# Mixture of experts on one core: trios of experts in two array passes, 11 units in place of 13, and weight buffers dealt by their last use

## What was changed

Thirteen units become eleven, in the order `SSPABABABPS`. S is one expert with up to 128 rows (three of them), P a pair with 64 rows each (two). A and B together hold three experts: A has the first with up to 96 rows and the first 32 rows of the shared one; B has the third with up to 96 rows and the last 32 rows of the shared one, so the shared expert's matrices are used in two units. The 96 rows of a matmul are cut into a piece of 64 columns and one of 32, so that a unit A or B has three matmuls where an S has one. A buffer that holds a shared expert's matrix is given back in B. Each load now takes the buffer whose last use comes first in the order of TensorE's steps, worked out when the program is built. An expert's rank by tokens sets its rows: the first three 128, the next six 96, the last seven 64. Additions of rows are 19 in a layer, where 16 were; row numbers beyond the 520 tokens, which stood for empty rows and went to spare rows in DRAM, are now skipped by a bounds check.

```diff
@@ -54,10 +54,11 @@
 RSQRT_SEED = 0x5F3759DF
 SLOTS = 6
 SLOTS_MOE = 9
-SINGLES = 10
-UNITS = SINGLES + (EXPERTS - SINGLES) // 2
-HALF = P // 2
-PAIRED = (2, 6, 11)
+KINDS = "SSPABABABPS"
+UNITS = len(KINDS)
+SINGLES = KINDS.count("S")
+WIDE = KINDS.count("A") + KINDS.count("B")
+HALF, QUARTER = P // 2, P // 4
 FIXED = 2
 ABSENT = 1025.0
 LISTS = UNITS + FIXED
@@ -71,44 +72,90 @@
 BIG = 3.0e38
 
 
+def segments():
+
+    one, wide, small, q, shared, out, ranks = 0, SINGLES, SINGLES + WIDE, 0, None, [], {}
+    for kind in KINDS:
+        if kind == "S":
+            out.append([(q, slice(0, P), 0)])
+            ranks[q], one, q = one, one + 1, q + 1
+        elif kind == "P":
+            out.append([(q, slice(0, HALF), HALF), (q + 1, slice(HALF, P), HALF)])
+            ranks[q], ranks[q + 1], small, q = small, small + 1, small + 2, q + 2
+        elif kind == "A":
+            shared = q + 1
+            out.append([(q, slice(0, P - QUARTER), QUARTER), (shared, slice(P - QUARTER, P), HALF)])
+            ranks[q], ranks[shared], wide, small, q = wide, small, wide + 1, small + 1, q + 2
+        else:
+            out.append([(q, slice(0, P - QUARTER), QUARTER), (shared, slice(P - QUARTER, P), P - QUARTER)])
+            ranks[q], wide, q = wide, wide + 1, q + 1
+    return out, [ranks[q] for q in range(EXPERTS)]
+
+
+SEGMENTS, RANK_AT = segments()
+ADDS = sum(len(parts) for parts in SEGMENTS)
+
+
 def places_of(u):
 
-    q = u + sum(1 for pair in PAIRED if pair < u)
-    return [q, q + 1] if u in PAIRED else [q]
-
-
-def ranks_in_sequence():
-
-    one, two, out = 0, SINGLES, []
+    return [q for q, rows, first in SEGMENTS[u]]
+
+
+def last_unit_of(q):
+
+    return max(u for u in range(UNITS) if q in places_of(u))
+
+
+def pieces_of(u):
+
+    out = []
+    for q, rows, first in SEGMENTS[u]:
+        cuts = [rows] if rows.stop - rows.start != P - QUARTER else [slice(0, HALF), slice(HALF, P - QUARTER)]
+        out += [(q, cut, cut is cuts[-1] and u == last_unit_of(q)) for cut in cuts]
+    return out
+
+
+def loads_in_order():
+
+    out = []
     for u in range(UNITS):
-        if u in PAIRED:
-            out += [two, two + 1]
-            two += 2
-        else:
-            out.append(one)
-            one += 1
+        new = [q for q in places_of(u) if not any(q in places_of(v) for v in range(u))]
+        out += [(q, j) for js in ((0, 1), (2,)) for q in new for j in js]
     return out
 
 
-def loads_in_order():
-
-    return [(q, j) for u in range(UNITS) for js in ((0, 1), (2,)) for q in places_of(u) for j in js]
+def slot_plan():
+
+    steps = [(0, 0), (0, 1)]
+    for u in range(UNITS):
+        steps += [(u + 1, 0), (u + 1, 1)] * (u + 1 < UNITS) + [(u, 2)]
+    last_use = [-1] * SLOTS_MOE
+    count = [1] * SLOTS + [0] * (SLOTS_MOE - SLOTS)
+    slot, load = {}, {}
+    for q, j in loads_in_order():
+        s = last_use.index(min(last_use))
+        slot[q, j], load[q, j] = s, count[s]
+        count[s] += 1
+        last_use[s] = steps.index((last_unit_of(q), j))
+    return slot, load, count, last_use
+
+
+SLOT, LOAD, LOADS, LAST_USE = slot_plan()
 
 
 def slot_of(q, j):
 
-    return loads_in_order().index((q, j)) % SLOTS_MOE
+    return SLOT[q, j]
 
 
 def load_of(q, j):
 
-    n = loads_in_order().index((q, j))
-    return n // SLOTS_MOE + (1 if n % SLOTS_MOE < SLOTS else 0)
+    return LOAD[q, j]
 
 
 def loads_of(s):
 
-    return sum(1 for q, j in loads_in_order() if slot_of(q, j) == s) + (1 if s < SLOTS else 0)
+    return LOADS[s]
 
 
 def const_layout():
...
@@ -468,13 +514,9 @@
         def cols(t):
             return slice(t * P, t * P + rows_of[t])
 
-        def halves_of(u):
-
-            return [slice(0, HALF), slice(HALF, P)] if u in PAIRED else [slice(0, P)]
-
         def adds_before(l, u):
 
-            return 16 * (1 + l * EXPERTS + places_of(u)[0])
+            return 16 * (1 + l * ADDS + sum(len(parts) for parts in SEGMENTS[:u]))
 
         def rows_at(t, j):
 
@@ -620,7 +662,7 @@
                     unit(weights[j][bass.ds(l * EXPERTS + expert[q], 1)], s, load_of(q, j), l)
 
                 if l + 1 < DEPTH:
-                    for s in (3, 4, 5):
+                    for s in sorted((3, 4, 5), key=lambda s: LAST_USE[s]):
                         layer_weights(s, l + 1)
                     sp.wait_ge(ht_ps, l * UNITS + UNITS)
                     sp.sem_inc(tick, 1)
@@ -1000,9 +1042,8 @@
 
                     pe.wait_ge(hot_ok, l * LISTS + FIXED + u + 1)
                     for t in range(TILES):
-                        for rows in halves_of(u):
-                            mm = pe.matmul(bank[0][rows, u * PAY:(u + 1) * PAY], hot[:, u % 2, t, rows], pay[:, t, :],
-                                           start=(t == 0), stop=(t == TILES - 1))
+                        mm = pe.matmul(bank[0][:, u * PAY:(u + 1) * PAY], hot[:, u % 2, t, :], pay[:, t, :],
+                                       start=(t == 0), stop=(t == TILES - 1))
                     mm.then_inc(idx_ps, 1)
 
                 def gathered(u):
@@ -1029,11 +1070,11 @@
                         for q in places_of(u):
                             landed(q, j)
                     for k in ks:
-                        for q, rows in zip(places_of(u), halves_of(u)):
+                        for q, rows, frees in pieces_of(u):
                             s = slot_of(q, j)
                             mm = pe.matmul(bank[2 + 2 * b + j][rows, :], xe_t[:, b, k, rows],
                                            slots[s][:, k * F:(k + 1) * F], start=(k == 0), stop=(k == KC - 1))
-                            if k == KC - 1:
+                            if k == KC - 1 and frees:
                                 mm.then_inc(slot_used[s], 1)
                     if ks[-1] == KC - 1:
                         pe.matmul(bank[7][0:1, 0:1], ones[:, 0:1], ones[:, 0:1], start=True, stop=True)\
@@ -1056,12 +1097,12 @@
                     pe.wait_ge(y_ok, l * 2 * UNITS + u * 2 + 1)
                     for k in ks:
                         for j in range(2):
-                            for q, rows in zip(places_of(u), halves_of(u)):
+                            for q, rows, frees in pieces_of(u):
                                 s = slot_of(q, 2)
                                 mm = pe.matmul(bank[j][rows, :], hid_t[:, b, k, rows],
                                                slots[s][:, k * D + j * F:k * D + (j + 1) * F],
                                                start=(k == 0), stop=(k == FC - 1))
-                                if k == FC - 1 and j == 1:
+                                if k == FC - 1 and j == 1 and frees:
                                     mm.then_inc(slot_used[s], 1)
                     if ks[-1] == FC - 1:
                         pe.matmul(bank[2 + 2 * b][0:1, 0:1], ones[:, 0:1], ones[:, 0:1], start=True, stop=True)\
@@ -1421,13 +1462,14 @@
                 def add_rows(e):
                     b = e % 2
                     pool.wait_ge(y_ok, l * 2 * UNITS + 2 * e + 3)
-                    for i, rows in enumerate(halves_of(e)):
+                    for i, (q, rows, first) in enumerate(SEGMENTS[e]):
                         pool.wait_ge(y_add, adds_before(l, e) + 16 * i)
                         pool.sem_inc(tick, 1)
                         n, at = (P, UNITS + 1 + e) if i else (rows.stop, e)
                         pool.indirect_dma_start(out=x_rows[:, :],
                                                 out_offset=bass.IndirectOffsetOnAxis(ap=rows_g[0:n, at:at + 1], axis=0),
-                                                in_=ye[0:n, b, :], in_offset=None, compute_op=ALU.add)\
+                                                in_=ye[0:n, b, :], in_offset=None, bounds_check=TOK - 1,
+                                                oob_is_err=False, compute_op=ALU.add)\
                             .then_inc(y_add, 16)
 
                 gather(0)
...
@@ -1947,12 +1990,15 @@
                 v.tensor_reduce(ranks[:, 1, :], rival, AX, ALU.add)
                 v.drain()
                 tt(place, across(1), cs("rank_at").unsqueeze(2).to_broadcast([P, EXPERTS, EXPERTS]), ALU.is_equal)
-                v.tensor_scalar(ranks[:, 2, :], ranks[:, 1, :], SINGLES - 0.5, float(HALF), ALU.is_gt, ALU.mult)
+                v.tensor_scalar(ranks[:, 2, :], ranks[:, 1, :], SINGLES - 0.5, None, ALU.is_gt)
                 tt(t16[4], t16[1], ranks[:, 1, :].unsqueeze(1).to_broadcast([P, TILES, EXPERTS]), ALU.mult)
                 v.drain()
                 tt(rival, place, iota_e.unsqueeze(1).to_broadcast([P, EXPERTS, EXPERTS]), ALU.mult)
-                tt(key[:, :, :], key[:, :, :], ranks[:, 2, :].unsqueeze(1).to_broadcast([P, TILES, EXPERTS]), ALU.add)
-                v.drain()
+                v.scalar_tensor_tensor(ranks[:, 2, :], ranks[:, 1, :], SINGLES + WIDE - 0.5, ranks[:, 2, :],
+                                       ALU.is_gt, ALU.add)
+                v.drain()
```

(42 more changed lines are left out.)

## What the kernel has to compute

```python
def hier_moe(h, w_rg, w_re, w_gate, w_up, w_down):
    B, T, D = h.shape                                   # D 1024, D_EXPERT 512, 16 experts
    x = h.reshape(B * T, D)
    gp = jax.nn.softmax((x @ w_rg).astype(jnp.float32), axis=-1)
    g_idx = jnp.argmax(gp, axis=-1)
    g_w = jnp.max(gp, axis=-1)
    el = (x @ w_re).astype(jnp.float32).reshape(-1, N_GROUPS, EXP_PER_GROUP)
    el = jnp.take_along_axis(el, g_idx[:, None, None], axis=1)[:, 0]
    tv, ti = lax.top_k(el, TOP_K)
    tw = jax.nn.softmax(tv, axis=-1) * g_w[:, None]
    eidx = g_idx[:, None] * EXP_PER_GROUP + ti
    gates = jnp.sum(jax.nn.one_hot(eidx, N_EXPERTS, dtype=jnp.float32) * tw[..., None], axis=1)
    hg = jnp.einsum('nd,edf->nef', x, w_gate)
    hu = jnp.einsum('nd,edf->nef', x, w_up)
    act = jax.nn.silu(hg) * hu * gates[..., None].astype(x.dtype)
    y = jnp.einsum('nef,efd->nd', act, w_down)
    return y.reshape(B, T, D)
```

## The kernel as it stood

| | |
|---|---|
| time, median of 3 runs | 1464.99 us (1463.94 to 1467.67) |
| the profiled execution: its own time, and its span | 1467.32 us, 1465.5 us |
| TensorE matmul (PE) busy | 1283.6 us, 88% of the span |
| VectorE (DVE) busy | 601.9 us, 41% |
| ScalarE (ACT) busy | 267.2 us, 18% |
| GpSimd (POOL) busy | 150.9 us, 10% |
| gate and up matmuls (L1034), into two kinds of banks | 163.0 + 145.0 us |
| down matmuls (L1061), buffers in the ring, and in feat | 126.9 + 56.9 us |
| chain that ended last | PE 61%, DVE 23%, DVEq 5%, issue 4%, DMA 4% |
| HBM read, written | 296.94 MB, 31.78 MB |

### One profiled run, no edit

The page is one execution under the profiler, slowest core; times in us unless marked ns, Lnnn a source line. Parts: engine busy times, 40 slices in busy tenths (PEclk is TensorE's granted clock), DMA queues, the critical chain, the costliest instruction groups (busy, mean ns, idle before and its releaser), DMA issues.

```text
span 1465.5 us, 15293 instructions
## 1 busy us (share of the span) xinstructions
PE 1283.6 (88%) x4590; PEld 607.9 (41%) x4590; DVE 601.9 (41%) x1242; ACT 267.2 (18%) x1106; POOL 150.9 (10%) x79
## 2 busy tenths in 40 slices
PE   4999976899489999999568999778994999999993
PEld 3434444445244444444133444444452444444441
DVE  4668976632561110111047699766316411111100
ACT  2004543220100000000010237423211000000000
POOL 0002420000000111100100033200000011101101
PEclk9989996799789999999869899958996999999997
DMA  9503431483385999999880035215924669999973
GB/s 298 221 1 110 144 108 58 136 303 151 109 316 191 341 385 372 392 385 315 268 254 0 1 110 173 80 57 158 358 103 147 250 216 377 388 376 378 383 256 94
DMA packets 104463, 321.04 MB, mean 219 GB/s; under 512 B 10824, under 2 KB 11394, under 8 KB 104316
## 3 DMA queue, kind: packets, MB, share of 16 engines
q1 hardware_dynamic: 90880, 281.10, 51.9%
q0 software_dynamic: 8000, 24.26, 7.3%
q10 hardware_dynamic: 5500, 14.67, 2.6%
HBM read 296.94 MB, written 31.78 MB: 224 GB/s over the span
## 4 chain that ended last, share of the span: by engine, by line
PE 61%; DVE 23%; DVEq 5%; issue 4%; DMA 4%; SPq 1%; ACT 1%; POOLq 0%; POOL 0%; ACTq 0%
PE pair L1034 14%; PE pair L1061 11%; PE bank L1034 10%; PE pair L940 8%; DVE bank L1582 6%; DVE conv L1568 5%; PE pair L699 4%; PE bank L659 4%; DMA x_rows<-qk_t,rows_g 2%; DVE ring L1467 2%; DVE u_t L1467 1%; PE pair L813 1%; DVE sc_dec L1645 1%; PE bank L880 1%; PE pair L816 1%
## 5 line engine op out<-in xcount | busy, mean ns | idle before, releaser
L1034 PE MATMUL pair<-ring,probs 128*128 128x512 f32 (+1 forms) x384 | 163.0, 611 | 1.9 <-DVE probs L1467 1.9
L1467 DVE TENSOR_TENSOR probs<-bank,vec_g 128x512 f32<-128x512 f32 x52 | 33.5, 685 | 301.2 <-PE bank L659 301.2
L1034 PE MATMUL bank<-ring,probs 128*128 128x512 f32 (+1 forms) x352 | 145.0, 606 | 0.0
L740 PE MATMUL pair<-ring,feat 128*128 128x512 f32 (+1 forms) x320 | 139.6, 625 | 1.6 <-ACT v_rows L1207 1.6
L1061 PE MATMUL pair<-ring,v_rows 128*128 128x512 f32 (+1 forms) x320 | 126.9, 594 | 1.9 <-DVE qk_t L2028 1.9
L699 PE MATMUL pair<-feat,ring 128*128 128x512 f32 x256 | 118.8, 627 | 9.0 <-DVE u_t L1467 8.0
L1401 POOL TENSOR_TENSOR w_last<-x 128x2048 f32<-128x2048 f32 x16 | 72.3, 4528 | 324.3 <-DMA x<-q_scr 248.1
L1428 POOL DMA_INDIRECT x_rows<-qk_t,rows_g x32 | 49.6, 1550 | 507.9 <-DVE qk_t L2028 433.8
L1568 DVE SCALAR_TENSOR_TENSOR conv<-u_t,conv_w,conv 128x512 f32<-128x512 f32 x120 | 90.2, 751 | 16.5 <-issue 12.3
L1582 DVE SCALAR_TENSOR_TENSOR bank<-u_t,conv_w,bank 128x512 f32<-128x512 f32 x116 | 87.6, 755 | 9.5 <-issue 0.9
L1034 PEld LDWEIGHTS pair<-ring,probs 128*128 128x128 f32 (+1 forms) x384 | 60.8, 176 | 68.0 <-issue 67.7
(11 more groups left out here) (274 smaller groups left out, 1586.9 us busy)
## 6 DMA issues: line engine op xcount, KB each, us to landing
ring<-in_w_gate SPq DMA_DIRECT2D x24, 2048.0 KB, 20.9
ring<-in_w_up SPq DMA_DIRECT2D x22, 2048.0 KB, 21.7
ring<-in_w_down SPq DMA_DIRECT2D x20, 2048.0 KB, 12.0
ring<-in_w_in SPq DMA_DIRECT2D x10, 2048.0 KB, 14.7
x<-in_cache_k SPq DMA_DIRECT2D x64, 256.0 KB, 3.3
x<-in_cache_v SPq DMA_DIRECT2D x64, 256.0 KB, 2.9
feat<-in_w_down SPq DMA_DIRECT2D x8, 2048.0 KB, 21.3
w_last<-in_w_gate SPq DMA_DIRECT2D x6, 2048.0 KB, 16.5
```

The source lines that it names most:

```text
L740: mm = pe.matmul(dst[j][rows_at(t, j), :], feat[:, k, cols(t)], ring[:, j, k * AW:(k + 1) * AW], start=(k == 0), stop=(k == KC - 1))
L1034: mm = pe.matmul(bank[2 + 2 * b + j][rows, :], xe_t[:, b, k, rows], slots[s][:, k * F:(k + 1) * F], start=(k == 0), stop=(k == KC - 1))
L1467: return v.tensor_tensor(out, in0, in1, op)
```

## Forecast, written ahead of the run

The prediction took TensorE to set the loop's time, with the load queue close behind. Per layer, 46 us saved less 15 us of load waits, 62 us in two layers, gave 1402 us, range 1375 to 1440.

## Timing with the edit

Change in run time: +15.1%.

The change makes the kernel slower: 1684.94 us (median of 4 runs, 1683.97 to 1691.24) against 1464.47 us for the kernel before beside it, a ratio of 1.151 with a 95% interval of 1.148 to 1.155. That is 220 us more. The profiled execution took 1691.24 us, its span is 1689.4 us.

A forecast was written before the change was run, and what follows sets the result against it.

The forecast's parts named there:

- The step that failed: In the loop over units: three matmuls on pieces of 64, 32 and 32 columns share one pass, as a pair's two do.
- The other side: A and B units: pieces of 32 columns not beside each other, second pass about 21 us, 160 us more; slower 0.12 overall.
- Two units fewer: In the loop over units: 2 x 23.0 = 46 us off the path in each layer, 92 us in two.
- Waits for loads: In each layer's loop: some 15 us of TensorE waits, first units A late in the sequence, then the last pair.
- The indirect transfers: In each layer: shrink to some 9 MB from 24.26 MB in two layers, as empty rows are skipped.
- extra pass for tokens beyond an expert's rows: Smaller danger: an expert with more tokens than its smaller share of rows, one more pass of some 45 us.

## Afterwards

### Why the prediction was wrong: unlike widths take turns, and each change of width costs

**The main cause.** The forecast was 1402 us, faster; measured were 1684.94 us, 220 us slower. A unit that holds part of a trio has matmuls of 64 columns beside matmuls of 32 columns of the array, and matmuls of unlike width do not run at the same time. Each gate, up or down phase of such a unit takes two passes of about 7 us and the changes between them, 15.88 us in place of 7.13 us. There are 2 layers x 6 units x 3 phases = 36 of them: 36 x 8.75 = 315 us more, less 92 us for the four units that were saved, is 223 us. Measured were 220 us. With all pieces of those units cut to 32 columns, and nothing else changed, a gate phase took 6.94 us and the kernel 1411.79 us, 273 us less. With one half of each pair of the old kernel cut into two pieces of 32, and nothing else changed, a pair's gate phase took the same 15.88 us and that kernel, in one run, 164 us more; 18 such phases at 8.75 us are 157 us.

**The step that failed.** The prediction read that a pair's 32 records need 7.02 us where a single unit's 16 need 7.06 us, and concluded that three matmuls on pieces of 64, 32 and 32 columns would share one pass too. The reading was right and the conclusion was not covered by it: every row it rested on showed two pieces of one width, and the change was the first to put 64 and 32 columns side by side in this loop. So the prediction counted one pass for each phase of a unit A or B where the runs show two, some 7 us where 15.88 us were measured. The number of matmuls was not the hindrance, since four of 32 columns ran at once. Left open is whether the weight loads or the matmuls of the two widths exclude each other, and whether another order than 64, 32, 32 would change it.

The Trainium skill, "TensorEngine Tiling (Array Packing)", section "Tiling Modes", lists 128×64 and 128×32 as configurations of their own and says: "Changing tiling mode (not just tile) drains the TensorE". The trace agrees: the pieces of 64 columns have no companion in the records, and with 14 changes of width fewer in a phase it took 14.00 us instead of 15.88 us, 0.13 us a change.

**The other side as it was given.** The prediction named the danger, a second pass of the six units, at 1625 us and with a small chance. The mechanism was near: it had the pieces of 32 columns fail to run beside each other, when they do, and it is the piece of 64 that stands alone. The size missed the changes of width: with each phase ordered so that the width changes once, the kernel took 1621.09 us; alternating at every step adds 36 x 1.88 = 68 us by the phases, and the two kernels differ by 64 us. The 1625 us come near these 1621.09 us because either reason gives two passes; that does not make the prediction's reason right.

**What was right, and hidden.** Two units fewer at 23.0 us each are worth 92 us in two layers as long as a unit keeps its length. With all pieces of the units A and B at 32 columns the next unit followed after 22.8 us. Waits for loads were expected to take some 15 us in each layer from this gain, ahead of late units A and of the last pair; in that run TensorE waited 17.2 us and 16.6 us for gate matrices, at a DMA share of 1.02 to 1.03 in the second layer, most of it ahead of the last unit A and of the last pair. Four gate phases behind these waits took 8.4 us more than others, where the granted clock had fallen (0.66 around the last wait, 1.00 behind it), which the prediction did not have, and the kernel took 1411.79 us, near the 1402 us forecast. The indirect transfers were put at 9 MB a layer and were 17.59 MB in two. In the changed kernel itself TensorE needed 49.4 us for a turn of the loop in place of 23.0 us and waited for none of the weight loads in it.

**What was not the cause.** The new dealing of the buffers and the skipping of empty rows, with the old thirteen units, took 1466.23 us, a ratio of 1.0007 (0.999 to 1.002) to the kernel before. No extra pass for tokens beyond an expert's rows ran: the trace of the changed kernel has no record of that pass's matmuls. The 45 us that the prediction set for such a pass are therefore shown by no run.

### What to carry to other kernels

Before packing matmuls into parts of the array, look whether any row of the trace shows that very mixture of shapes running at once; two equal pieces say nothing of two unlike ones. Keep all pieces that are to share a pass at one width, even if that means more matmuls: here four of 32 columns took 6.94 us a phase where 64, 32 and 32 took 15.88 us. Where widths must differ, group them, because each change costs too, and when TensorE is shortened, work out at once whether the load queue behind it still keeps up.

### What the runs showed of the hardware

Four float32 matmuls of 32 columns each, three of them streaming the same matrix, run at once: their records start within 0.02 us of each other and the next four follow after 0.43 us. A phase with 4 such pieces took 6.94 us, one with 2 pieces of 64 columns 7.13 us and one with a single piece of 128 columns 7.06 us for its 16 records, so the finer cut cost nothing here. Pieces of 64 and of 32 columns, in the order 64, 32, 32, did not run at once in either of the two kernels that had it, and alternating between them costs about 0.13 us for each change besides (15.88 us a phase in place of 14.00 us, for 14 changes more). In the trace the loss looks like work and not like waiting: the matmul records are all about 0.6 us long, TensorE is busy for 100 us of 100 us at a granted clock of 1.00, and it is the starts of the records that show one width at a time.
